# Latent heads' queries and keys in half units of two heads, with both parts of the latents as one moving operand

## What was changed

Each unit of four heads and two chunks becomes two units of two heads and one chunk, which holds all four 128-row tiles of the latent for its two heads. The two parts of the latents, hi and lo, lie side by side and are one moving operand of 512 columns, so a block of weights gets one matmul of 512 columns and one of 256. A head's bank then holds the hi x hi and lo x hi sums in columns 0 to 255 and the hi x lo sum in 256 to 511. ScalarE copies the second half out, and VectorE adds the first onto it. The chunk is loaded by four transfers of 128 KB where there were two of 256 KB.

```diff
--- before.py
+++ after.py
@@ -21,6 +21,8 @@
 RING = 4
 KT = D // P
 UC = KT // KC
+
+HALF, HALF_KC = UNIT // 2, 2 * KC
 EPS = 1e-6
 NEG = -1e30
 
@@ -63,7 +65,7 @@
         yield ("kr", l), 2
         yield from ((("zb", l, i), UC) for i in range(2))
         yield ("uq_rope", l), 2
-        yield from ((("nope", l, i), 2) for i in NOPE_ORDER)
+        yield from ((("nope", l, i, b), 1) for i in NOPE_ORDER for b in range(2))
         yield from ((("vb", l, i), 2) for i in range(2))
         yield from ((("o_diff", l, i), UC // 2) for i in range(4))
         yield from ((("o_mla", l, i), UC // 2) for i in range(4))
@@ -376,7 +378,7 @@
             for c in range(c0, c0 + n):
                 if key[0] in ("kr", "dt"):
                     size[c], narrow[c] = CHUNK // 2, {"kr": ROPE, "dt": SH}[key[0]]
-                slot_sum[c % RING] += 32
+                slot_sum[c % RING] += 64 if key[0] == "nope" else 32
                 landed_at[c] = slot_sum[c % RING]
 
 
@@ -432,8 +434,13 @@
                 uq = w_uq[l * QR:(l + 1) * QR, :].rearrange("k (h c) -> k h c", h=MH)
                 ukv = w_ukv[l * KVR:(l + 1) * KVR, :].rearrange("k (h c) -> k h c", h=MH)
                 low_rank(("uq_rope", l), uq, NOPE, ROPE, 0, 8)
-                for i in NOPE_ORDER:
-                    low_rank(("nope", l, i), uq if i < 2 else ukv, 0, NOPE, 4 * (i % 2), 4)
+                for i, b in itertools.product(NOPE_ORDER, range(2)):
+
+                    c, w, h0 = UNITS["nope", l, i, b][1], uq if i < 2 else ukv, 4 * (i % 2) + 2 * b
+                    slot_free(c)
+                    for k in range(HALF_KC):
+                        dst = raw[:, c % RING, k * HALF:(k + 1) * HALF].rearrange("p (h c) -> p h c", h=2)
+                        sp.dma_start(dst, w[k * P:(k + 1) * P, h0:h0 + 2, 0:NOPE]).then_inc(landed[c % RING], 16)
                 for i in range(2):
                     low_rank(("vb", l, i), ukv, NOPE, MV, 4 * i, 4)
                 wo = w_out[l * D:(l + 1) * D, :]
@@ -494,6 +501,26 @@
                             pe.matmul(o, wh, ah, start=first, stop=False, skip_group_check=True)
                             pe.matmul(o, wh, al, start=False, stop=False, skip_group_check=True)
                             ins = pe.matmul(o, wl, ah, start=False, stop=final, skip_group_check=True)
+                    ins.then_inc(used, 1)
+                    hook(j)
+
+            def half_unit(key, tiles, hook=no_hook):
+
+                _, c0, chunks = UNITS[key]
+                begin(key)
+                for j in range(chunks):
+                    s = (c0 + j) % RING
+                    pe.wait_ge(split, c0 + j + 1)
+                    for kk in range(HALF_KC):
+                        k = j * HALF_KC + kk
+                        for f in range(2):
+                            wh = w_hi[:, s, kk * HALF + f * P:kk * HALF + (f + 1) * P]
+                            pe.matmul(bank(key, f), wh, a[:, tiles[k], :, :].rearrange("p i s -> p (i s)"),
+                                      start=k == 0, stop=False, skip_group_check=True)
+                        for f in range(2):
+                            wl = w_lo[:, s, kk * HALF + f * P:kk * HALF + (f + 1) * P]
+                            ins = pe.matmul(bank(key, f)[:, 0:S], wl, a[:, tiles[k], 0, :], start=False,
+                                            stop=k == chunks * HALF_KC - 1, skip_group_check=True)
                     ins.then_inc(used, 1)
                     hook(j)
 
@@ -802,8 +829,7 @@
                     for h, (score_at, _, _, _) in enumerate(MLA_AT):
                         if slot == score_at:
                             if h == 0:
-                                pe.wait_ge(evac_a, OUT_A["nope", l, 3])
-                                pe.wait_ge(evac_v, OUT_V["nope", l, 3])
+                                pe.wait_ge(evac_v, OUT_V["nope", l, 3, 1])
                             mla_score(h)
                     if slot == KR_AT:
                         kr_turn()
@@ -825,7 +851,8 @@
                 for n, i in enumerate(NOPE_ORDER):
                     if n == 1:
                         have_turned(("c", l), 3)
-                    col_unit(("nope", l, i), C[4 * (i // 2):], lambda j: layer_slot(SLOT["nope"] + 2 * n + j))
+                    for b in range(2):
+                        half_unit(("nope", l, i, b), C[4 * (i // 2):], lambda j: layer_slot(SLOT["nope"] + 2 * n + b))
                 for i in range(2):
                     row_unit(("vb", l, i), C[4:], lambda j: layer_slot(SLOT["vb"] + 2 * i + j))
 
@@ -1319,17 +1346,18 @@
 
                 layer_unit(("uq_rope", l), latent_turned(tok[:, 0, 2048:2048 + UNIT]), SLOT["uq_rope"])
 
-                def cols_behind_heads(dst, h):
+                def lows_behind_heads(dst, h):
 
                     def evac(key):
+                        b0 = BANKS[key][0]
                         act.wait_ge(scored, head_no("diff", l, h) + 1)
-                        cols_out(dst)(key)
+                        act.copy(dst, ps[:, b0:b0 + 2, S:2 * S]).then_inc(evac_a, 1)
                     return evac
 
                 for n, i in enumerate(NOPE_ORDER):
-                    f0 = 8 * (i // 2) + 4 * (i % 2)
-                    layer_unit(("nope", l, i), cols_behind_heads(qkT[:, f0:f0 + 2, :], 4 * (i % 2) + 3),
-                               SLOT["nope"] + 2 * n)
+                    for b in range(2):
+                        f0, h = 8 * (i // 2) + 4 * (i % 2) + 2 * b, 4 * (i % 2) + 2 * b + 1
+                        layer_unit(("nope", l, i, b), lows_behind_heads(qkT[:, f0:f0 + 2, :], h), SLOT["nope"] + 2 * n + b)
                 for i in range(2):
                     layer_unit(("vb", l, i), rows_behind_head(tok[:, 0, i * UNIT:(i + 1) * UNIT], 4 * i + 3),
                                SLOT["vb"] + 2 * i)
@@ -1925,17 +1953,18 @@
 
                 layer_unit(("uq_rope", l), latent_turned(tok[:, 1, 2048:2048 + UNIT]), SLOT["uq_rope"])
 
-                def cols_behind_heads(dst, h):
+                def highs_onto(dst):
 
                     def evac(key):
-                        dve.wait_ge(scored, head_no("diff", l, h) + 1)
-                        cols_out(dst)(key)
+                        b0 = BANKS[key][0]
+                        dve.wait_ge(evac_a, OUT_A[key])
+                        dve.tensor_tensor(dst, dst, ps[:, b0:b0 + 2, 0:S], ALU.add).then_inc(evac_v, 1)
                     return evac
 
                 for n, i in enumerate(NOPE_ORDER):
-                    f0 = 8 * (i // 2) + 4 * (i % 2) + 2
-                    layer_unit(("nope", l, i), cols_behind_heads(qkT[:, f0:f0 + 2, :], 4 * (i % 2) + 3),
-                               SLOT["nope"] + 2 * n)
+                    for b in range(2):
+                        f0 = 8 * (i // 2) + 4 * (i % 2) + 2 * b
+                        layer_unit(("nope", l, i, b), highs_onto(qkT[:, f0:f0 + 2, :]), SLOT["nope"] + 2 * n + b)
                 for i in range(2):
                     layer_unit(("vb", l, i), rows_behind_head(tok[:, 1, i * UNIT:(i + 1) * UNIT], 4 * i + 3),
                                SLOT["vb"] + 2 * i)
```

## What the kernel has to compute

```python
q_b = jnp.einsum('bsr,re->bse', _rms_norm(c_q, mla_q_norm_g[l]), w_uq[l])
q_b = q_b.reshape(b, seq, MLA_HEADS, MLA_NOPE_DIM + MLA_ROPE_DIM)      # 8 heads, 128 + 64
q_nope, q_rope = q_b[..., :MLA_NOPE_DIM], q_b[..., MLA_NOPE_DIM:]
...
kv = jnp.einsum('bsr,re->bse', _rms_norm(c_kv, mla_kv_norm_g[l]), w_ukv[l])
kv = kv.reshape(b, seq, MLA_HEADS, MLA_NOPE_DIM + MLA_V_DIM)
k_nope, v_b = kv[..., :MLA_NOPE_DIM], kv[..., MLA_NOPE_DIM:]
```

## Where the time went without the edit

| | |
|---|---|
| median of the runs | 2408.24 us |
| profiled execution | 2408.39 us, span 2406.9 us, granted clock 0.998 |
| TensorE busy | 2389.5 us, 99% |
| VectorE busy | 1524.7 us, 63% |
| ScalarE busy | 1168.0 us, 49% |
| chain that ended last | PE 95%, DVE 3%, ACT 1%, DMA 1% |
| data moved | 436.67 MB, 181 GB/s |

### Profiler output for the unedited kernel

The page is one execution under the profiler, slowest core; times in us unless marked ns, Lnnn a source line. Parts: engine busy times, 40 slices in busy tenths (PEclk is TensorE's granted clock), DMA queues, the critical chain, the costliest instruction groups (busy, mean ns, idle before and its releaser), DMA issues.

```text
span 2406.9 us, 32500 instructions
## 1 busy us (share of the span) xinstructions
PE 2389.5 (99%) x13002; PEld 2057.1 (85%) x13002; DVE 1524.7 (63%) x2254; ACT 1168.0 (49%) x1724; POOL 69.8 (3%) x93
## 2 busy tenths in 40 slices
PE   9999999999999999999999999999999999999998
PEld 8888888888888888888889999888888888888886
DVE  6555776655567576554566678665765665666667
ACT  5445564544456554444554446853644444444443
POOL 0000000000000000000000002310000000000000
PEclk9999999999999999999999999999999999999999
DMA  8666554666655456666555665555566666666664
GB/s 291 190 195 181 157 154 139 176 191 192 192 158 149 140 184 186 190 189 195 167 143 163 182 181 188 175 184 183 177 201 191 190 194 190 190 191 190 193 192 140
DMA packets 254290, 436.67 MB, mean 181 GB/s; under 512 B 28323, under 2 KB 53411, under 8 KB 253628
## 3 DMA queue, kind: packets, MB, share of 16 engines
q1 hardware_dynamic: 249744, 420.34, 58.4%
q0 software_dynamic: 2288, 10.94, 1.3%
q10 hardware_dynamic: 2108, 3.32, 0.4%
HBM read 432.40 MB, written 4.24 MB: 181 GB/s over the span
## 4 chain that ended last, share of the span: by engine, by line
PE 95%; DVE 3%; ACT 1%; DMA 1%; issue 1%; POOL 0%; SPq 0%; ACTq 0%; DVEq 0%
PE ps L517 19%; PE ps L556 17%; PE ps L558 17%; PE ps L560 17%; PE ps L521 10%; PE ps L494 3%; PE ps L496 3%; PE ps L495 3%; DVE w_lo L1576 1%; PE ps L614 1%; DMA raw<-in_w_in 1%; PE ps L591 1%; ACT w_hi L1068 1%; PE ps L718 0%; PE ps L719 0%
## 5 line engine op out<-in xcount | busy, mean ns | idle before, releaser
L1576 DVE TENSOR_TENSOR w_lo<-raw,w_hi 128x1024 fp32r<-128x1024 f32 x796 | 974.8, 1227 | 792.6 <-ACT w_hi L1068 792.0
L1068 ACT CAST w_hi<-raw 128x1024 fp32r<-128x1024 f32 x796 | 832.2, 1048 | 1021.4 <-PE ps L560 507.1
L517 PE MATMUL ps<-a,w_hi 128*128 128x512 f32 x2048 | 645.2, 396 | 2.2 <-DVE a L1633 1.9
L556 PE MATMUL ps<-w_hi,a 128*128 128x512 f32 x1824 | 578.5, 398 | 0.0
L558 PE MATMUL ps<-w_lo,a 128*128 128x512 f32 x1824 | 563.6, 390 | 0.0
L560 PE MATMUL ps<-w_hi,a 128*128 128x512 f32 x1824 | 562.4, 389 | 0.0
L521 PEld LDWEIGHTS ps<-a,w_lo 128*128 128x128 f32 x2048 | 384.7, 188 | 90.9
L560 PEld LDWEIGHTS ps<-w_hi,a 128*128 128x128 f32 x1824 | 342.4, 188 | 73.3
L558 PEld LDWEIGHTS ps<-w_lo,a 128*128 128x128 f32 x1824 | 342.3, 188 | 73.3
L521 PE MATMUL ps<-a,w_lo 128*128 128x256 f32 x2048 | 402.5, 278 | 0.0
L556 PEld LDWEIGHTS ps<-w_hi,a 128*128 128x128 f32 x1824 | 333.6, 188 | 65.5 <-issue 4.0
(11 more groups left out here) (237 smaller groups left out, 1444.3 us busy)
## 6 DMA issues: line engine op xcount, KB each, us to landing
raw<-in_w_in SPq DMA_DIRECT2D x384, 512.0 KB
raw<-in_w_out SPq DMA_DIRECT2D x128, 512.0 KB
raw<-in_w_up SPq DMA_DIRECT2D x128, 512.0 KB
raw<-in_w_down SPq DMA_DIRECT2D x128, 512.0 KB
raw<-in_w_ukv SPq DMA_DIRECT2D x32, 256.0 KB
raw<-in_w_uq SPq DMA_DIRECT2D x24, 256.0 KB
arena<-sums_scratch POOLq DMA_DIRECT2D x16, 256.0 KB, 4.2
arena<-in_rows_c POOLq DMA_DIRECT2D x3, 1024.0 KB, 7.3
```

Of the source, the lines that this page charges most:

```text
L517: pe.matmul(bank(key, f), wh, a[:, tiles[k], :, :].rearrange("p i s -> p (i s)"), start=k == 0, stop=False, skip_group_check=True)
L556: pe.matmul(bank(key, t), a[:, tiles[k], 0, tokens[t]], wh, start=k == 0, stop=False)
L1068: act.copy(w_hi[:, s, 0:size[c]], raw[:, s, 0:size[c]]).then_inc(rounded, 1)
L1576: dve.tensor_tensor(w_lo[:, s, 0:size[c]], raw[:, s, 0:size[c]], w_hi[:, s, 0:size[c]].bitcast(F32), ALU.subtract).then_inc(split, 1)
```

## Measured

Run time stayed within half a per cent, up by 0.48%.

| | before | after |
|---|---|---|
| median of 5 runs | 2408.44 us (2408.21 to 2409.43) | 2420.56 us (2419.27 to 2420.58) |
| ratio to before | | 1.0048, 95% interval 1.0037 to 1.0059 |
| profiled execution, span | 2408.39 us, 2406.9 us | 2420.58 us, 2419.1 us |

The kernel is slower by 12.1 us. First the page of the kernel after: its span, the table of busy times (busy us, share of the span, number of instructions), and one of the costliest groups.

What follows compares the result with a forecast made beforehand. TensorE, busy 99% of the span, was taken to set the pace. Stops of 13 us less 1.5 saved were put at 11, taken as 9.5 for possible overlap: 2417.7 us, range 2410.5 to 2424.

Steps and rivals of the forecast that it cites:

- The saving in matmuls: Latent units: the wide form saves 0.0075 to 0.0125 us a weight block, 1.0 to 1.6 us over both layers.
- The stop of 0.6 us before the second half unit: TensorE starts it at about 307.4 us but needs the rotary queries' bank, whose copy ends at 308.1: 0.6 us.
- The stop before the fourth: At 314.8 us it needs the second copied out, late behind ScalarE's softmax and VectorE's rotation: 2.7 to 3.2 us.
- The stops before the fifth, the eighth and the first value unit: Later bank waits in each layer, estimated by carrying the engines' lists on: 0.5, 1.5 and 1 us.
- The sum of the stops: All bank waits of TensorE in the latent units together: 6 to 7 us a layer, 13 in all.
- This second deduction: Over the whole kernel, some stops may be overlapped by work the walk puts too late: 11 us taken as 9.5.
- the rival in the forecast: VectorE and ScalarE, idle over a third, run ahead; no stop, only the saving, 2406.7 us; no separate chance given.

## Afterwards

### Why the prediction was right, and where its sizes were off

The forecast was 2417.7 us, slower with a chance of 0.81; measured were 2420.56 us.

The main cause: TensorE waited for PSUM banks in five places a layer, 6.2 us a layer, or 12.4 us for the kernel. A unit may start once the unit two before it is copied out of PSUM. With units of one chunk (2.8 us) this bank is wanted at half the former distance, while ScalarE and VectorE came to the copy only at their old places, for the longest stop behind the softmax of a head and the rotation of the queries. With both copies moved ahead of those steps, and nothing else of the change altered, the kernel took 2408.9 us against 2408.5 before and 2420.6 after. The forecast named this cause.

Step by step:

- The saving in matmuls was forecast at 1.0 to 1.6 us for the kernel. At the steady pace a weight block took 0.3475 us for 0.359, 1.5 us for 128 blocks; over whole half units, which are slower behind each stop, it was about 1.1. The Trainium skill, "TensorE: Matmul & The Clock Gate", section "Back-to-back issue gap", gives an isolated matmul a fixed 2.5 ns beside its columns; an estimate from that page is 0.3 us for the 128 blocks that have one matmul less. The traces' steady pace shows 1.5 us for the same blocks, and it decides.
- The stop of 0.6 us before the second half unit, at the bank of the rotary queries, was 0.89 us. TensorE wanted the bank at 307.28 us and went on at 308.17, 0.1 us behind the end of VectorE's copy. The forecast had these two times at 307.4 and 308.1, which are 0.7 us apart and not 0.6; each was off by another 0.1.
- The stop before the fourth, forecast at 2.7 to 3.2 us, was 2.12. The mechanism was the forecast one, both engines late, VectorE last, at 317.98 us where the forecast had 317.5 or up to 0.7 later. The mis-sized part is the other end: the forecast let the unit reach the bank at 314.8 us, without its own first stop; it reached it at 315.96, since two earlier stops had moved it back by 1.3 and the saving forward a little.
- Not forecast was a stop of 0.44 us before the third: VectorE adds the first half unit only behind the first turn of the rotation, until 312.84 us.
- The stops before the fifth, the eighth and the first value unit were forecast at 0.5, 1.5 and 1 us and were none, 1.90 and 0.83. The sum of the stops was forecast at 6 to 7 us a layer and was 6.2. That the sum fits so well is partly luck, since single stops were missed by 0.2 to 0.8 us both ways.
- Its 13 us of stops less 1.5 are 11.5, which it wrote as 11, and from that it took off another 1.5 for overlap with work that it might have put too late. This second deduction was wrong. The shortest run of the kernel after, which by its time had no stretch at half clock, came 10.8 us behind the kernel before, and 12.4 of stops less 1.1 saved less 0.4 for a short stop that went away is 10.9, with nothing overlapped. Of the 2.6 us by which the change cost more than the forecast 9.5, this term is 1.3.
- Left out was the clock. In the first layer TensorE ran at half clock for 3.6 us just after its longest stop, which cost 1.5 us. That is about the distance of the shortest run, 2419.27 us, from the 2420.56 of the four others, and it is the other half of what the forecast missed.

Of the rival in the forecast, that the two engines run ahead because they idle over a third of the time, nothing was seen. Their idle time was no help, as it lay at other places of their lists. With ScalarE's copy alone moved ahead the kernel took 2422.4 us, more than with neither: the rounding of the next chunk came later, VectorE's split and add behind it too, and the stop before the first value unit grew by 1.5 us. And with three matmuls of 256 columns put back and two independent copies, the half units still cost 9.4 us at full clock. So the new operand and its copy by two engines in turn are not the main cause, though they add: the stops are 6.2 us a layer with them and 4.9 without.

The Trainium skill, "Perfetto Trace Analysis", section "Identifying Performance Opportunities", says that a gap which repeats on the engine that should be saturated can mean too little PSUM for the next tile. The traces agree that the gaps repeat (the same five, to 0.01 us, in both layers) and that they end when a bank comes free. But with the same four banks and the copies moved ahead four of the five were gone: here it was enough to change the order of the copies. Whether more banks would have done it too, no run shows.

### What to carry to other kernels

When a unit of work is made smaller and the number of its buffers stays, ask first when each buffer is copied out, item by item along the list of the copying engine, and not how busy that engine is. Put the copy ahead of the steps that follow in program order, on every engine that takes part: here that gave back 11.7 of 12.1 us, while on one engine alone it cost another 1.8. Two engines that copy one result in turn free it when the later one is through, and the profile may name the other. A forecast of several stops has to carry each stop forward into the time at which the next bank is wanted.

### What the runs showed of the hardware

TensorE's granted clock fell to half behind a stop of 2.1 us. These are two windows of the kernel after, the same stretch of work in the first and in the second layer. Columns: the stretch and its length, busy us of TensorE, weight loads, VectorE, ScalarE and GpSimd with their counts, the granted clock, DMA share, GB/s.

```profile
318.80:322.50 3.70, 3.70 (x15) 3.17 (x15) 2.94 (x8) 0.00 (x0) 0.00 (x0) 0.54 0.41 120
767.70:771.40 3.70, 3.70 (x27) 3.35 (x26) 3.14 (x9) 1.33 (x3) 0.00 (x0) 1.00 0.44 127
```

In the first layer TensorE stood from 315.96 to 318.08 us, began at full clock, 2.4 GHz, and some 0.8 us later fell to 1.2 GHz until 322.5. Two blocks then took 1.28 us in place of 0.70. In the second layer the same stop of 2.12 us left the clock at 1.00. So one stop was followed by a loss of 1.5 us and its twin by none, in one and the same execution.

The profile of the kernel with three matmuls of 256 columns put back shows it twice more, near the start and in the second layer:

```profile
11.90:15.40 3.50, 3.50 (x13) 2.92 (x13) 2.23 (x4) 1.04 (x1) 0.00 (x0) 0.52 1.06 390
766.30:769.60 3.30, 3.30 (x17) 3.30 (x17) 3.19 (x9) 0.00 (x0) 0.00 (x0) 0.50 0.25 74
```

In the first of these TensorE had been idle for 2.06 us and fell to half clock 0.8 us after it went on, as above; in the second it had been idle for 1.89 us, ahead of the fourth half unit, and fell almost at once. In the six profiled executions TensorE worked at half clock in these three stretches only. These profiles have nine idle times of 1.89 to 2.11 us; behind the other six the clock stayed at 1.00. With the two long stops filled with matmuls on constants the profiled execution has no such idle time and no such stretch, and three runs of four took 2419.2 to 2419.4 us. That the idle time brings the half clock is likely and not shown, and what decides between one such stop and the next stays open.
